# Routing rows earlier in a hybrid decoder step: exponentials moved, ranks from one prefix product, sums of squares between transposes

**Profiler page.** The page is one execution under the profiler, slowest core; times in us unless marked ns, Lnnn a source line. Parts: engine busy times, 40 slices in busy tenths (PEclk is TensorE's granted clock), DMA queues, the critical chain, the costliest instruction groups (busy, mean ns, idle before and its releaser), DMA issues.

```text
span 1673.0 us, 26759 instructions
## 1 busy us (share of the span) xinstructions
PE 1430.7 (86%) x11370; PEld 1121.6 (67%) x11370; DVE 717.2 (43%) x1224; ACT 408.6 (24%) x574; POOL 98.8 (6%) x160
## 2 busy tenths in 40 slices
PE   5999999997877599659999489989999648999855
PEld 3677777676666377448888367777777437788744
DVE  3377798445552452431111469599110320111116
ACT  3455551123223001311111222732100321111102
POOL 0111122000000000020000200000000020000020
PEclk9999999997877699679999689999999868999986
DMA  9565319300000642289998630003021138999732
GB/s 360 204 252 221 131 51 383 129 27 2 3 2 16 224 145 96 116 336 340 356 354 291 229 155 1 0 27 127 26 76 58 51 136 313 353 354 352 307 119 106
DMA packets 67508, 285.63 MB, mean 171 GB/s; under 512 B 7377, under 2 KB 24017, under 8 KB 43729
## 3 DMA queue, kind: packets, MB, share of 16 engines
q1 hardware_dynamic: 61872, 264.27, 42.6%
q0 software_dynamic: 5536, 19.93, 3.3%
HBM read 232.43 MB, written 51.74 MB: 170 GB/s over the span
## 4 chain that ended last, share of the span: by engine, by line
PE 69%; DVE 16%; DMA 5%; ACT 4%; issue 3%; POOL 1%; SPq 1%; POOLq 0%; DVEq 0%; ACTq 0%
PE acc L698 24%; PE acc L1042 15%; PE acc L1050 7%; PE acc L730 3%; PE acc L1172 2%; PE acc L741 2%; PE acc L718 2%; PE acc L709 2%; PE acc L828 1%; PE acc L1138 1%; DVE big L1877 1%; DVE yT L1904 1%; PE acc L775 1%; ACT hT L1313 1%; DMA yT<-xs 1%
## 5 line engine op out<-in xcount | busy, mean ns | idle before, releaser
L698 PE MATMUL acc<-hT,ring 128*128 128x288 f32 x1792 | 444.0, 409 | 10.0 <-ACT hT L1313 7.8
L698 PEld LDWEIGHTS acc<-hT,ring 128*128 128x128 f32 x1792 | 340.7, 191 | 114.7 <-issue 11.7
L1042 PEld LDWEIGHTS acc<-zT,ring 128*128 128x128 f32 x2176 | 253.5, 195 | 20.4 <-issue 14.3
L1042 PE MATMUL acc<-zT,ring 128*128 128x128 f32 x2176 | 254.4, 279 | 4.6 <-ACT zT L1343 2.3
L1050 PE MATMUL acc<-ring,zT 128*128 128x512 f32 x272 | 124.9, 602 | 8.6 <-DVE zT L2251 2.9
L2251 DVE TENSOR_TENSOR zT<-zT,acc 128x256 f32<-128x256 f32 x32 | 13.5, 421 | 235.0 <-ACT zT L1348 235.0
L2256 DVE COPY yT<-acc 128x1024 f32<-128x1024 f32 x32 | 39.2, 1224 | 124.8 <-PE acc L1050 124.8
L1050 PEld LDWEIGHTS acc<-ring,zT 128*128 128x128 f32 x272 | 48.9, 189 | 64.4 <-issue 62.2
L1348 ACT ACTIVATE zT<-acc 128x256 f32<-128x256 f32 x32 | 12.3, 385 | 316.8 <-PE acc L1042 316.8
L1033 PE MATMUL acc<-cst,yT 128*128 128x128 f32 x272 | 37.6, 284 | 39.0 <-DMA yT<-xs 39.0
L698 PE MATMUL acc<-yT,ring 128*128 128x288 f32 x256 | 63.9, 412 | 0.1
(11 more groups left out here) (441 smaller groups left out, 1852.8 us busy)
## 6 DMA issues: line engine op xcount, KB each, us to landing
ring<-in_w SPq DMA_DIRECT2D x102, 1024.0 KB, 8.0
ring<-in_w_mod_mix SPq DMA_DIRECT2D x24, 1024.0 KB, 9.3
ring<-in_w_mod_ffn SPq DMA_DIRECT2D x24, 1024.0 KB, 6.9
yT<-xs SPq DMA_DIRECT2D x34, 512.0 KB, 8.6
ring<-in_w_in SPq DMA_DIRECT2D x16, 1024.0 KB, 9.1
ys<-yT SPq DMA_DIRECT2D x32, 512.0 KB, 8.0
xs<-S SPq DMA_DIRECT2D x3, 4096.0 KB, 26.2
ring<-in_glu SPq DMA_DIRECT2D x8, 1024.0 KB, 7.8
```

What stands on the lines that cost most here:

```text
L698: mm = pe.matmul(ps[:, b, 0:HT], w[:, k, :], rhs[:, k, HT * b:HT * b + HT], start=(k == 0), stop=(k == KD - 1))
L1042: mm = pe.matmul(acc[:, H_ACC, x, P * f:P * (f + 1)], wv[:, f, k, :], xt[:, k, :], start=(k == 0), stop=(k == KD - 1), skip_group_check=True)
```

**Timings so far.**

- median of 3 runs: 1672.38 us (1671.41 to 1674.83)
- profiled execution, own time: 1674.93 us
- its span: 1673.0 us
- mean granted clock: 0.904
- PE busy: 1430.7 us (86%)
- DVE busy: 717.2 us (43%)
- ACT busy: 408.6 us (24%)
- POOL busy: 98.8 us (6%)

**Reference program.**

```python
lg = (t @ w_rg + b_rg)                       # 4 groups
pg = softmax(lg); g_idx = argmax(lg); p_group = pg[g_idx]
le = (t @ w_re + b_re).reshape(-1, 4, 4)[g_idx]
pe = softmax(le); top_p, top_i = top_k(pe, 2)
top_p = top_p / sum(top_p) * p_group
e_idx = g_idx * 4 + top_i                    # two of 16 experts a token
comb = sum(one_hot(e_idx, 16) * top_p[..., None], 1)
hid = silu(t @ w1[e]) * (t @ w3[e]) * comb   # experts 1024 -> 256 -> 1024
out = hid @ w2[e]
...
x = x + gate * out
y = x * rsqrt(mean(x * x) + eps) * w         # the next norm
```

**Modification.** Five edits, the same in both layers.

- ACT loads the table with the exponential before the logits come. The exponential of the groups stands between the second and the third `tm` copy. DVE no longer waits for it ahead of the experts' one-hots; the sum and the reciprocal that need it stand behind them.
- The ranks come from one product of the triangle with the one-hots of all five tiles and a block of zeros (96 columns), and five products with a matrix of ones, each added to all later tiles and to the totals, which is the sixth block: 6 matmuls where 20 were.
- DVE reads ranks and totals from PSUM without copies. It works out `row_of` first and signals `rows_chosen`, for which the scatter waits, and only then `over`, which signals `routed`.
- The sums of squares behind the combining stand between the turns: those of tile t - 2 behind turn t, and the last two behind the last turn. One accumulator is held for them (`hold`, `release`).
- SP waits for the gather of tile 2, no longer of tile 4, before it loads the next weights.

```diff
-                for t, c0, n in tiles:
-                    for b in range(t + 1):
-                        before = ones[:, 0:n] if b < t else cst[0:n, TRIU, 0:n]
-                        pe.matmul(ps[0:n, 0, E * t:E * (t + 1)], before, chosen[2][0:P if b < t else n, b, :],
-                                  start=(b == 0), stop=(b == t), skip_group_check=True)
-                for t, c0, n in tiles:
-                    mm = pe.matmul(ps[:, 1, 0:E], ones[0:n, :], chosen[2][0:n, t, :], start=(t == 0), stop=(t == 4))
+                pe.matmul(ps[:, 0, 0:6 * E], cst[:, TRIU, :], chosen_and_zeros, start=True, stop=False,
+                          skip_group_check=True)
+                for b, c0, n in tiles:
+                    mm = pe.matmul(ps[:, 0, E * (b + 1):6 * E].rearrange("p (t e) -> p t e", e=E), ones[0:n, :],
+                                   bc(chosen[2][0:n, b, :], 1, 5 - b), start=False, stop=(b == 4),
+                                   skip_group_check=True)
...
-                sp.wait_ge(gathered[4], at(f"g{layer}_4"))
+                sp.wait_ge(gathered[2], at(f"g{layer}_2"))
...
+            def tile_sums(i, t):
+
+                ps = buf(f"ssq{i}")
+                _, c0, n = tiles[t]
+                pe.wait_ge(squares_ready, at(f"nsq{i}_{t}"))
+                for b in range(2):
+                    lo, hi = max(c0, HT * b), min(c0 + n, HT * b + HT)
+                    for k in range(KD if lo < hi else 0):
+                        mm = pe.matmul(ps[:, b, lo - HT * b:hi - HT * b], ones[:, :], zT[:, k, lo:hi],
+                                       start=(k == 0), stop=(k == KD - 1), skip_group_check=True)
+                return mm
...
+                i = 2 * layer + 2
+                hold(f"ssq{i}")
                 for t, c0, n in tiles:
                     pe.wait_ge(combined, at(f"o{layer}_{t}"))
...
                     mm.then_inc(acc_full, 1)
+                    if t >= 2:
+                        tile_sums(i, t - 2)
+                for t in (3, 4):
+                    mm = tile_sums(i, t)
+                release(f"ssq{i}")
+                count(f"ssq{i}")
+                mm.then_inc(acc_full, 1)
...
+            def rows_and_route(layer):
+
+                load_table(ACT.Exp)
                 act.wait_ge(acc_full, filled(f"rtq{layer}"))
...
+                row_copies(layer, 0, 2)
+                act.wait_ge(group_diff_ready, at(f"rga{layer}"))
+                act.activation(rtv["ge"], rtv["ge"], ACT.Exp).then_inc(
+                    group_exp_ready, up(group_exp_ready, f"rgb{layer}"))
+                act.wait_ge(group_exp_ready, now(group_exp_ready))
+                row_copies(layer, 2, 5)
...
                 dve.wait_ge(group_diff_ready, now(group_diff_ready))
-                dve.wait_ge(group_exp_ready, at(f"rgb{layer}"))
-                step(dve.tensor_reduce(r["pg"], r["ge"], AX.X, ALU.add))
-                step(dve.reciprocal(r["pg"], r["pg"]))
-
                 step(tt(r["t16"], le, bc(r["ohg"], 3, 4), ALU.mult))
...
                 dve.wait_ge(expert_diff_ready, now(expert_diff_ready))
+                dve.wait_ge(group_exp_ready, at(f"rgb{layer}"))
+                step(dve.tensor_reduce(r["pg"], r["ge"], AX.X, ALU.add))
+                step(dve.reciprocal(r["pg"], r["pg"]))
                 dve.wait_ge(expert_exp_ready, at(f"reb{layer}"))
...
-                step(dve.tensor_copy(r["rank"][:, 0:4, :], ps[:, 0, 0:4 * E].rearrange("p (t e) -> p t e", e=E)))
-                step(dve.tensor_copy(r["rank"][0:TS, 4, :], ps[0:TS, 0, 4 * E:5 * E]))
-                dve.tensor_copy(r["tot"], ps[:, 1, 0:E]).then_inc(dve_drained, up(dve_drained, f"read:rk{layer}"))
+                ranks = flatbuf(f"rk{layer}", 6, E)
+                for c in range(1, -(-T // P)):
+                    step(stt(r["chunks"], ranks[:, 5, :], P * c + 0.5, r["chunks"], ALU.is_ge, ALU.add))
+                start(ts(r["pos"], ranks[:, 0:5, :], P + 0.5, None, ALU.is_ge))
+                tt(r["rank"], ranks[:, 0:5, :], bc(cst[:, MISC, 8:8 + E], 1, 5), ALU.add).then_inc(
+                    dve_drained, up(dve_drained, f"read:rk{layer}"))
...
-                dve.tensor_copy(row_of[:, :, :], r["row"]).then_inc(routed, 1)
+                dve.tensor_copy(over[:, :], r["over"]).then_inc(routed, 1)
+                dve.wait_ge(rows_chosen, layer + 1)
...
-                pool.wait_ge(routed, layer + 1)
+                pool.wait_ge(rows_chosen, layer + 1)
```

More of the change, by code:

```diff
@@ L423, in buf @@
         def buf(name):
-            return acc[:, use(name) % NACC, :, :]
+            return acc[:, book.get(("buf", name), 0), :, :]
         def flatbuf(name, n, w):
@@ L675, in _, with await_reader, hold, count @@
         def _(pe):
-            state = {"n": 0}
-            def begin(name):
-                n = state["n"]
-                book["use", name] = n
-                book["name", n] = name
-                if n >= NACC:
-                    last = book["name", n - NACC]
-                    pe.wait_ge(reader(last), at("read:" + last))
-                state["n"] += 1
-                return acc[:, n % NACC, :, :]
+            state = {"n": 0, "free": list(range(NACC)), "last": {}}
+            def await_reader(i):
+                last = state["last"].get(i)
+                if last:
+                    pe.wait_ge(reader(last), at("read:" + last))
+            def hold(name):
+                i = state["free"].pop(0)
+                await_reader(i)
+                book["buf", name] = i
+                return acc[:, i, :, :]
+            def count(name):
+                book["use", name] = state["n"]
+                state["n"] += 1
+            def release(name):
+                i = book["buf", name]
+                state["last"][i] = name
+                state["free"].append(i)
+            def begin(name):
+                ps = hold(name)
+                release(name)
+                count(name)
+                return ps
             def weights(n):
@@ L1054, in moe @@
             def moe(layer):
-                for n in range(state["n"] - NACC, state["n"]):
-                    last = book["name", n]
-                    pe.wait_ge(reader(last), at("read:" + last))
+                for i in range(NACC):
+                    await_reader(i)
                 first = unit_no["moe", layer, 0]
@@ L1319, in norm, with row_copies @@
                 act.wait_ge(prompt_input_ready, now(prompt_input_ready))
-            def rows_out(layer):
+            def row_copies(layer, first, last):
+                for t, c0, n in tiles[first:last]:
+                    act.wait_ge(acc_full, filled(f"tm{layer}_{t}"))
+                    act.activation(htok[t][0:n, :], flatbuf(f"tm{layer}_{t}", 1, D)[0:n, 0, :], ACT.Copy).then_inc(
+                        act_drained, up(act_drained, f"read:tm{layer}_{t}"))
+                    act.wait_ge(act_drained, now(act_drained))
+            def rows_and_route(layer):
+                load_table(ACT.Exp)
                 act.wait_ge(acc_full, filled(f"rtq{layer}"))
@@ L1331, in rows_out @@
                         act.wait_ge(s, 16 * (H // 2))
-                for t, c0, n in tiles:
-                    act.wait_ge(acc_full, filled(f"tm{layer}_{t}"))
-                    act.activation(htok[t][0:n, :], flatbuf(f"tm{layer}_{t}", 1, D)[0:n, 0, :], ACT.Copy).then_inc(
-                        act_drained, up(act_drained, f"read:tm{layer}_{t}"))
-                    act.wait_ge(act_drained, now(act_drained))
+                row_copies(layer, 0, 2)
[4 more added lines that the diff above has]
+                row_copies(layer, 2, 5)
+                act.wait_ge(expert_diff_ready, at(f"rea{layer}"))
+                act.activation(rtv["e2"], rtv["e2"], ACT.Exp).then_inc(
+                    expert_exp_ready, up(expert_exp_ready, f"reb{layer}"))
+                act.wait_ge(expert_exp_ready, now(expert_exp_ready))
             def moe(layer):
@@ L2523, in gather @@
             def gather(layer):
+                pool.wait_ge(routed, layer + 1)
                 n_over = pool.value_load(over[0:1, 8:9], min_val=0, max_val=NOVER)
```

64 lines of the change are left out of this document (19 added, 45 removed).

**After the run.** Run time went down by 1.7%.

The changed kernel takes 1644.05 us (median, 1642.54 to 1644.98), the kernel before beside it 1672.62: a ratio of 0.9826, 95% interval 0.9814 to 0.9838, 28.6 us less. That lies in the range of 1635 to 1650, and above the likeliest case's own 1636 to 1643. The profiled execution took 1644.98 us; its span is 1643.2 us where it was 1673.0, 29.8 less, and the sum of the prediction was 33.6.

A forecast was written before the change was run, and what follows sets the result against it. The prediction took the unbroken routing chain up to the first expert and the tail's sums of squares to bound the kernel; 28.8 us from routing plus 1.5 and 3.3 from the tails made 33.6, so 1639 us, range 1635 to 1650.

The forecast's parts named there:

- the likeliest case: The forecast itself, 33.6 us gained and about 1639 us, own range 1636 to 1643, chance 0.60.
- The exponential and the ranks: Routing: DVE's wait and two moved rows go, 5.77 us a layer; twelve rank records at the high clock gain 6.65.
- the rival's 2.5: Ranks in routing: their time in us if the clock stays low, 2.1 more in both layers; chance 0.15.
- The row numbers: DVE's way to `row_of` in routing: copies out of PSUM and `over` leave the chain, 2.0 us gained a layer.
- the rival with a chance of 0.05: Routing: first weights behind the modulation blocks come last, experts start no earlier, only the tail's 4.8 us gained: 1668; chance 0.05.
- so the same loads meet the same scatter: Routing: first weights wait for modulation blocks that move with the ranks, so routing's whole 14.4 us a layer carries on.
- The tail of layer 0: Sums of squares between the turns end 3.2 us earlier, less 1.7 for early loads beside gathers: 1.5 us gained.
- between 0 and 2.8: Tail of layer 0: us by which six early loads delay the gathers of tiles 3 and 4; 1.7 taken.
- the 960 that it had named as a sign of being wrong: Tail of layer 0: turn 3 was to start at 956.0; waiting past 960 would show the prediction wrong.
- The rival that the loads push the gathers aside: Tail of layer 0: six loads served first, first square 11.9 us later, layer 0 loses 8.7, time 1649; chance 0.12.
- The tail of layer 1: Sums of squares between the turns, no load following, end at 1655.8 and not 1659.1: 3.3 us gained.
- The low clock: Rival: clock stays at 0.50 until turn 4 is done, ranks cost 2.1 us more in both layers, time 1647; chance 0.15.

The follow-up runs named there:

- e7_exp_rank: The kernel before with the exponential edit and the rank product, DVE's copies out of PSUM and the order of `over` and `row_of` as before: 1646.67 us.
- after: The profile of the changed kernel, all five edits against the kernel before: median 1644.05 us, profiled execution 1644.98 us.
- e2_square0: The changed kernel with ACT's square of tile 0 ahead of the weighting of tile 3, early loads kept: 1639.67 us.
- e14_block_early: The changed kernel with layer 0's first modulation block behind the ranks moved ahead of the logits, so two weight loads go out earlier: 1636.85 us.
- e6_exp_only: The kernel before with only the exponential taken off the one-hot path, still 40 rank records: 1659.21 us.
- e9_rank_only: The kernel before with only the rank product, twelve records in place of forty, still behind DVE's wait for the exponential: 1662.61 us.
- e4_routing_only: The routing edits alone on the kernel before: sums of squares behind all turns, SP waits for the gather of tile 4: 1646.11 us.
- e1_gather4: The changed kernel with one edit undone, SP again waiting for the gather of tile 4 before it loads the next weights: 1636.18 us.
- before: The profile of the kernel without the change: median 1672.62 us.
- e5: The kernel before with only the new tail: sums between the turns, SP waiting for the gather of tile 2: 1669.94 us.
- e3_both: The changed kernel with SP waiting for the gather of tile 4 and the square of tile 0 ahead of the weighting of tile 3: 1637.5 us.

**Why the prediction was right, and where it was off.**

*The exponential and the ranks* were right together: 12.42 forecast, 12.23 in e7_exp_rank, and the clock was up for the ranks as argued. The margin was narrow: in after it fell at some 691.3, 0.6 us behind the last rank record, and in layer 1 of e2_square0 and e14_block_early the same records ran at the low clock, at 2.9 us and not the rival's 2.5. How the gain splits between the two edits was not right, as e6_exp_only and e9_rank_only show.

*The row numbers* are the step that failed: "each us taken out of the chain ahead of the scatter starts the experts one us earlier". In layer 0 this stops being true once `row_of` comes early enough; the loads released by the modulation blocks are as late, and the 2.0 us are worth nothing there, and 1.4 in layer 1. The mechanism is that of the rival with a chance of 0.05, the loads behind the modulation blocks as the last to come, but it takes only these 2.0 us, since the loads move along with the ranks. The sum for layer 0 (14.4, measured 13.4) came near in part by luck: 12.3 us are the earlier end of the ranks, and 0.7 come from the modulation block behind them, which runs in part at the high clock now (5.34 us in after, 3.64 in e4_routing_only, 6.43 before), so that the loads go sooner. The prediction had set the loads aside with "so the same loads meet the same scatter". The time between landing and `row_of` had been on view, 20.0 us against 17.0, and was used for the tail alone.

*The tail of layer 0* was forecast at 3.2 less 1.7. Without the early loads it is 2.66 (e1_gather4), so that term is 0.5 too large; the hindrance "between 0 and 2.8" is 3.6 in the profile of after, and 2.8 in the mean, where 1.7 was taken because the gathers were "nearly through". They were not: in after the loads went out at 931.27, when gather 3 had still 3.8 us to go. Turn 3 starts at 945.98; counted from the last copy that is 959.8 on the times of before, 3.8 us behind the prediction's 956.0 and only just short of the 960 that it had named as a sign of being wrong. The rival that the loads push the gathers aside by 11.9 us falls. The Trainium skill (DMA: Bandwidth & Descriptors, "Queues, rings and completion order") has a DMA engine take turns between its queues; the 2.1 to 3.6 us agree with a share, and not with a place behind 6.3 MB.

*The tail of layer 1* was forecast at 3.3; it was 1.74 in after, 2.9 in e5, 2.4 in the mean. In after, ACT's weighting of tile 3 started 24.3 us behind the last copy and not 22.8, with no load beside its gather; the square of tile 0 followed 0.7 us later than reckoned, and the clock rose 6.0 us after the sums began, at some 1619.8 (granted 0.61 from 1619 to 1620), where I had "3.7 to 4.85". Why that gather was late stays open.

Against the sum, routing is 1.4 us short and the tails 4.0, and the loops, the stretch between the layers and the start gave 1.6 that was not forecast: 3.8 us less gain. Another 1.6 us come from the step to the median: the profiled execution of before lay 2.55 us above it, that of after only 0.93, a difference well inside the spread of the logits' start.

*The low clock* had a chance of 0.15 as a whole. It does not hold as a whole, and comes in pieces that differ between executions: the ranks of layer 1 in e2_square0 and e14_block_early, the long sums in both layers of e3_both and in layer 1 of e2_square0.

**What to carry to other kernels.**

When a chain that ends in a transfer is shortened, measure the landing from each start that leads to it, in several kernels: loads that share the transfers can set it, and then the chain's own us are worth nothing. Loads sent early cost what is still in flight on the path. Parts measured alone need not add up: here the ranks' price hung on when the clock fell, and each edit moved them against that.

**What the runs showed of the hardware.**

The granted clock fell while TensorE was busy: in after at some 691.3, in the modulation blocks, whose records have 32 columns of weights (the window from 691 to 692 above, busy 1.00, clock 0.67), in e6_exp_only at 690.0, in the ranks themselves, and in e3_both at 942, in sums that had run at 1.00. A pause came before each, 2.28, 2.27 and 0.81 us, and one of 0.46 us before the long sums of 8.99 us in layer 1 of e2_square0; but in its layer 0 a pause of 2.22 us ahead of the sums of tile 1 left the long sums at 7.36 us. The Trainium skill (TensorE: Matmul & The Clock Gate, "A second HAM failure mode: psum-queue depth-cycling") says that short pauses between groups of matmuls make the clock go back and forth; e3_both, layer 1 of e2_square0 and the ranks of layer 1 agree, layer 0 of e2_square0 does not, and nothing here tells when a pause does it.

The same twelve rank records of layer 1 took 1.6 us in after and 2.9 in e2_square0, whose edit lies in the tail. Up to `row_of` that makes 2.5 us: 1.3 in the ranks, ahead of which the clock had fallen in the pause (at some 1324.1), and 1.3 in the logits, where it rose 6.0 us behind their start and not 3.1. No edit of mine controlled that.
